# Query blocks scored between expert items, fewer filler matmuls, weights at a padded pitch and lookup tables made on the chip

### What is the reference?

```python
def peer(h, wq, subkeys, U, V):                      # PEER_TOPK = 16, PEER_NKEYS = 128
    def one(xb):                                     # 128 tokens
        q = (xb @ wq).reshape(PEER_BLOCK, PEER_HEADS, 2, PEER_DK)
        s = jnp.einsum("nhpk,pek->nhpe", q, subkeys)
        sv, si = lax.top_k(s, PEER_TOPK)
        cand = (sv[:, :, 0, :, None] + sv[:, :, 1, None, :]).reshape(PEER_BLOCK, PEER_HEADS, PEER_TOPK * PEER_TOPK)
        fv, fi = lax.top_k(cand, PEER_TOPK)
        i1 = jnp.take_along_axis(si[:, :, 0], fi // PEER_TOPK, axis=-1)
        i2 = jnp.take_along_axis(si[:, :, 1], fi % PEER_TOPK, axis=-1)
        idx = i1 * PEER_NKEYS + i2
        g = jax.nn.softmax(fv.astype(jnp.float32), axis=-1).astype(xb.dtype)
        act = jax.nn.gelu(jnp.einsum("nhed,nd->nhe", U[idx], xb), approximate=False)
        return jnp.einsum("nhe,nhed->nd", g * act, V[idx])
    return lax.map(one, hb).reshape(B, T, D)

for l in range(DEPTH):                               # DEPTH = 2
    # six modulation rows: silu(cond) @ mod_w[l] + mod_b[l]
    x = x + m[2] * mixer(modulate(rms_norm(x, norm1_g[l]), m[0], m[1]))
    x = x + m[5] * peer(modulate(rms_norm(x, norm2_g[l]), m[3], m[4]))
y = rms_norm(x, final_g)
```

### What was edited?

The third query block's product stays before item 0; its turn comes before item 1 and its scoring before item 2, and the gates of the second block go ahead of it on ScalarE. The fourth block's product is cut into two halves at items 7 and 8, its turn is at item 9 and its scoring at item 11. Ten fillers before the last items become five. The weights lie in memory with rows of 20 KB of which 16 KB are read. The loaded table has 1081 columns where it had 2047; the other selection matrices, the second halves of the cosines and the signed sines are made by GpSimd and VectorE from it. Left out of the diff: the host's code for the tables, the names of the views, and the unchanged copies to EXPAND, which now stand behind the new tables.

```diff
PIECE = KH * D
+PITCH = PIECE + D
 RING = 4
...
 _t = 0
-for _name, _n in (("ident", P), ("row_kind", 2 * ROWS), ("pair", P), ("cos", 3 * HD), ("sin", 3 * HD), ("mask", 2),
+for _name, _n in (("ident", P), ("row_kind", 2 * ROWS), ("cos", 3 * HD // 2), ("sin", 3 * HD // 2), ("mask", 2),
                   ("token_kind", 2 * WINDOW), ("pool", 4 * ROWS),
-                  ("shift", 2 * P), ("kmask", TOPK), ("band", 2 * ROWS), ("near_band", ROWS), ("near_head", 4),
-                  ("send", P), ("group", GROUPS),
+                  ("shift", 2 * ROWS), ("of_half", 2), ("send", GROUP), ("group", GROUPS),
                   ("iota", TOPK), ("rowat", TOPK),
-                  ("quarter", 4 * ROWS)):
+                  ("quarter", ROWS), ("of_quarter", 4)):
     TABLE[_name] = (_t, _n)
...
 TABLE_W = _t
-TABLE_EARLY = TABLE["pair"][0]
+TABLE_EARLY = TABLE["cos"][0]
+WIDE = {}
+_t = 0
+for _name, _n in (("pair", P), ("cos", 3 * HD), ("sin", 3 * HD), ("shift", 2 * P), ("kmask", TOPK), ("band", 2 * ROWS),
+                  ("near_band", ROWS), ("near_head", 4), ("of_eight", GROUP), ("send", P), ("quarter", 4 * ROWS)):
+    WIDE[_name] = (_t, _n)
+    _t += _n
+WIDE_W = _t
...
 SEND_AT = (2, 17, 29)
-ITEMS_AT = (2, 17, 29)
-FOURTH_AT = 5
-ROWS_AT = {1: 4, 3: 5, 5: 6}
+ITEMS_AT = (3, 17, 29)
+FOURTH_AT = {"query": 7, "turn": 9, "scores": 11}
+ROWS_AT = {1: 4, 4: 5, 6: 6}
 CONV_AT = 44
 ROW4_AT = 48
-BESIDE = [{("m1.0", 0): 6, ("m1.0", 1): 10, ("m1.1", 0): 15, ("m1.1", 1): 19, ("m0.5", 0): 24, ("m0.5", 1): 28,
+BESIDE = [{("m1.0", 0): 9, ("m1.0", 1): 12, ("m1.1", 0): 15, ("m1.1", 1): 19, ("m0.5", 0): 24, ("m0.5", 1): 28,
            ("m1.2", 0): 47},
...
 TAKE_AT = [{14: "m1.0", 23: "m1.1", 32: "m0.5"}, {22: "m1.5"}]
-CLOCK_AT = {APART - 4: 3, APART - 3: 2, APART - 2: 2, APART - 1: 2, APART: 1}
+CLOCK_AT = {APART - 4: 2, APART - 3: 1, APART - 2: 1, APART - 1: 1}
 ROW_TURN = {name: i for i, name in enumerate(("m0.1", "m0.4", "m1.1", "conv", "m1.4", "final"))}
...
                     sp.wait_ge(sem("v_used"), last_item(BUFFER[n]) + 1)
-                dst, src = piece_buffer(n), w_kv if n == PIECE0["kv"] else weights[n - (n > PIECE0["kv"]), :, :]
+                dst, src = piece_buffer(n), w_kv if n == PIECE0["kv"] else weights[n - (n > PIECE0["kv"]), :, 0:PIECE]
                 sp.dma_start(dst[:, 0:src.shape[1]], src).then_inc(ring_in[BUFFER[n]], 16)
...
             pool.wait_ge(sem("table_rest"), 16)
...
             pool.wait_ge(sem("hf_act"), KC // 2)
...
                 pool.tensor_copy(HT[:, :, row:row + n], HW[:, :, w:w + (n - 1) * step + 1:step]).then_inc(sem("own_turned"), 1)
+
+            of_cos, of_sin = (tab(name, 6, HD // 4) for name in ("cos", "sin"))
+            to_cos, to_sin = (MADE[:, WIDE[name][0]:WIDE[name][0] + 3 * HD].rearrange("p (a b c) -> p a b c", b=2, c=HD // 4) for name in ("cos", "sin"))
+            pool.tensor_copy(to_cos[:, :, 0, :], of_cos).then_inc(sem("turns_made"), 1)
+            pool.tensor_copy(to_cos[:, :, 1, :], of_cos).then_inc(sem("turns_made"), 1)
+            pool.tensor_scalar(to_sin[:, :, 0, :], of_sin, -1.0, None, ALU.mult).then_inc(sem("turns_made"), 1)
+            pool.tensor_copy(to_sin[:, :, 1, :], of_sin).then_inc(sem("turns_made"), 1)
+            for kind, k0, n in ((1, 0, NSAMPLE), (0, NSAMPLE, NPROMPT), (1, NALL, PAST)):
+                pool.tensor_copy(MASK[:, k0:k0 + n], MASKS[:, kind:kind + 1].to_broadcast([P, n])).then_inc(sem("mask_made"), 1)
+            pool.tensor_tensor(PAIR.rearrange("p (a b) -> p a b", a=2), IDENT[:, 0:ROWS].unsqueeze(1).to_broadcast([P, 2, ROWS]),
+                               IDENT[:, ROWS:P].unsqueeze(1).to_broadcast([P, 2, ROWS]), ALU.add).then_inc(sem("pair_made"), 1)
+            pool.tensor_tensor(QUARTER, tab("quarter").unsqueeze(1).to_broadcast([P, 4, ROWS]),
+                               tab("of_quarter").unsqueeze(2).to_broadcast([P, 4, ROWS]), ALU.mult).then_inc(sem("wide_made"), 1)
+            for j in range(2):
+                pool.tensor_tensor(SHIFT[:, j, :].rearrange("p (a b) -> p a b", a=2), tab("shift", 2, ROWS)[:, j:j + 1, :].to_broadcast([P, 2, ROWS]),
+                                   tab("of_half").unsqueeze(2).to_broadcast([P, 2, ROWS]), ALU.mult).then_inc(sem("wide_made"), 1)
+            pool.tensor_copy(SEND.rearrange("p (a b) -> p a b", b=TOPK), tab("send").unsqueeze(2).to_broadcast([P, GROUP, TOPK]))\
+                .then_inc(sem("wide_made"), 1)
+            pool.wait_ge(sem("pair_made"), 1)
...
             for i, (l, j, h, g) in enumerate(ITEMS[:APART]):
...
-            pe.wait_ge(sem("table_rest"), 16)
             pe.wait_ge(sem("pool_copied"), 1)
...
             pe.wait_ge(sem("q_copied"), 1)
+            pe.wait_ge(sem("pair_made"), 1)
+            pe.wait_ge(sem("wide_made"), 4)
             for g in range(2):
...
                 queries(2)
-                turn_queries(2)
-                key_scores(2)
                 for i in mine:
                     at = i - mine[0]
-                    if at == FOURTH_AT:
-                        queries(3)
+                    if at == 1:
+                        turn_queries(2)
+                    if at == 2:
+                        key_scores(2)
+                    if FOURTH_AT["query"] <= at < FOURTH_AT["query"] + 2:
+                        k0 = KH * (at - FOURTH_AT["query"])
+                        queries(3, range(k0, k0 + KH))
+                    if at == FOURTH_AT["turn"]:
                         turn_queries(3)
+                    if at == FOURTH_AT["scores"]:
                         key_scores(3)
...
-            act.wait_ge(sem("table_rest"), 16)
+            act.wait_ge(sem("bands_made"), 2)
             act.wait_ge(sem("max_made"), 1)
...
                 token_rows(3)
-                queries(2)
-                turn_queries(2)
-                key_scores(2)
                 gates(1)
...
                     at, s = i - mine[0], i % GATHERS
-                    if at == FOURTH_AT:
+                    if at == 1:
+                        queries(2)
+                    if at == 2:
+                        turn_queries(2)
+                    if at == 3:
+                        key_scores(2)
+                    if at == FOURTH_AT["turn"]:
                         queries(3)
+                    if at == FOURTH_AT["turn"] + 1:
                         turn_queries(3)
+                    if at == FOURTH_AT["scores"] + 1:
                         key_scores(3)
...
-            dve.wait_ge(sem("table_rest"), 16)
+            eight = IDENT.rearrange("p (a b) -> p a b", b=TOPK)
+            own.mark(V.tensor_reduce(KMASK, IDENT.rearrange("p (a b) -> p b a", b=TOPK), AX.X, ALU.add))
+            own.mark(V.tensor_reduce(OF_EIGHT, eight, AX.X, ALU.add))
+            own.mark(V.tensor_scalar(BAND, IDENT, 0.0, None, ALU.mult))
+            own.do(V.tensor_scalar(NEAR_BAND, IDENT[:, 0:ROWS], 0.0, None, ALU.mult))
+            V.tensor_copy(BAND[:, ROWS - GROUP:ROWS], OF_EIGHT).then_inc(sem("bands_made"), 1)
+            V.tensor_reduce(NEAR_BAND[:, OWN:OWN + NEAR], OF_EIGHT.rearrange("p (a b) -> p b a", b=NEAR), AX.X, ALU.add).then_inc(sem("bands_made"), 1)
+            own.do(V.tensor_reduce(NEAR_HEAD, OF_EIGHT.rearrange("p (a b) -> p a b", b=NEAR), AX.X, ALU.add))
             dve.wait_ge(sem("qk_squares"), 1)
...
+            dve.wait_ge(sem("turns_made"), 4)
             turns = [(QK[:, h:Q_SLOT:KVH, :], ROPE[:, h:Q_SLOT:KVH, :], COS[:, 0:2, :], SIN[:, 0:2, :]) for h in range(KVH)]
...
-        "weights": np.stack(stream), "w_kv": columns(w_in[:, q_w:q_w + kv_w]),
+        "weights": np.pad(np.stack(stream), ((0, 0), (0, 0), (0, PITCH - PIECE))), "w_kv": columns(w_in[:, q_w:q_w + kv_w]),
...
```

More of the change, by code:

```diff
@@ L223, in build_step @@
         TAB = sb("TAB", [P, TABLE_W])
+        MADE = sb("MADE", [P, WIDE_W])
         PAR = sb("PAR", [2 * NVEC, HALF])
@@ L267, in tab, with wide @@
             return view(TAB, at, *(dims or (n,)))
-        IDENT, PAIR, QUARTER = tab("ident"), tab("pair"), tab("quarter", 4, ROWS)
-        COS, SIN, MASKS = tab("cos", 3, HD), tab("sin", 3, HD), tab("mask")
+        def wide(name, *dims):
+            at, n = WIDE[name]
+            return view(MADE, at, *(dims or (n,)))
+        IDENT, PAIR, QUARTER = tab("ident"), wide("pair"), wide("quarter", 4, ROWS)
+        COS, SIN, MASKS = wide("cos", 3, HD), wide("sin", 3, HD), tab("mask")
         ROW_KIND, TOKEN_KIND = tab("row_kind", 2, ROWS), tab("token_kind", 2, WINDOW)
[L272 to L275, removed]
+        POOLA, SHIFT = tab("pool", 4, ROWS), wide("shift", 2, P)
+        KMASK, BAND, IOTA, ROWAT = wide("kmask"), wide("band"), tab("iota"), tab("rowat")
+        NEAR_BAND, NEAR_HEAD = wide("near_band"), wide("near_head")
+        SEND, OF_GROUP, OF_EIGHT = wide("send"), tab("group"), wide("of_eight")
         XA = view(AREA_A, 0, TILES, D)
@@ L396, in _ @@
             pool.wait_ge(sem("table_rest"), 16)
[L397 to L405, removed]
```

(37 more changed lines are left out.)

### Where does the old version spend its time?

How to read it: one execution, slowest core, us unless ns; L and a number is a source line. 1 busy time by engine, 2 the same in 40 slices (tenths; PEclk the granted TensorE clock), 3 DMA queues, 4 the chain that set the end, 5 groups by cost and what they waited for, 6 DMA issues and landing times.

```text
span 617.8 us, 5356 instructions; the slowest of 8 cores (608.4 to 617.8 us)
## 1 busy us (share of the span) xinstructions
PE 460.6 (75%) x1869; PEld 155.9 (25%) x1869; DVE 252.7 (41%) x760; ACT 162.5 (26%) x435; POOL 114.8 (19%) x119
## 2 busy tenths in 40 slices
PE   0989989876786478677368999668778578766695
PEld 0537443443131012111001233224333212111121
DVE  1220531264742455463333322011676466663442
ACT  4121241032331322321223220101332432422232
POOL 0012000003223212322122000000124323433330
PEclk9988778786687657666555689875767756755569
DMA  8999999999999998999999999999999799999990
GB/s 273 344 331 337 341 343 342 337 343 341 333 334 337 342 343 295 320 341 341 335 343 342 329 346 330 344 344 336 327 316 317 263 333 327 332 326 339 348 354 29
DMA packets 22973, 200.45 MB, mean 324 GB/s; under 512 B 2714, under 2 KB 3322, under 8 KB 4898
## 3 DMA queue, kind: packets, MB, share of 16 engines
q0 software_dynamic: 14416, 102.77, 49.9%
q1 hardware_dynamic: 8064, 97.06, 45.6%
q10 hardware_dynamic: 466, 0.27, 0.2%
HBM read 199.78 MB, written 0.31 MB: 324 GB/s over the span
## 4 chain that ended last, share of the span: by engine, by line
DMA 40%; PE 39%; DVE 10%; ACT 6%; issue 3%; SPq 1%; POOL 0%; DVEq 0%; ACTq 0%
DMA GBUF<-peer_uv,IDX 29%; PE PS L480 10%; PE PS L796 9%; DMA GBUF<-weights 6%; DMA RINGB<-weights 5%; PE PS L686 4%; DVE GBUF L1302 3%; PE PS L573 2%; PE PS L516 2%; PE PS L738 2%; PE PS L456 2%; PE PS L591 1%; PE PS L716 1%; ACT AREA_D L967 1%; PE PS L730 1%
## 5 line engine op out<-in xcount | busy, mean ns | idle before, releaser
L796 PE MATMUL PS<-GBUF,AREA_D 128*64 128x512 f32 x392 | 154.4, 898 | 97.7 <-ACT AREA_D L967 97.4
L429 POOL DMA_INDIRECT GBUF<-peer_uv,IDX x94 | 100.6, 1071 | 426.3 <-PE PS L796 216.5
L1302 DVE CUSTOM_DVE_ANT_0 GBUF<-GBUF,AREA_A 128x1024 f32<-128x1024 f32 x64 | 77.9, 1224 | 90.3 <-DMA GBUF<-peer_uv,IDX 90.1
L796 PEld LDWEIGHTS PS<-GBUF,AREA_D 128*64 128x64 f32 x392 | 27.8, 178 | 208.8 <-ACT AREA_D L967 186.5
L965 ACT ACTIVATE GEL<-DOT 128x1 f32<-128x1 f32 x98 | 19.7, 201 | 211.4 <-DVE DOT L1302 211.4
L480 PE MATMUL PS<-RINGB,CONDX 128*64 128x512 f32 x176 | 58.8, 828 | 0.1
L967 ACT ACTIVATE AREA_D<-TAB,GEL 128x64 f32<-128x64 f32 x98 | 34.1, 348 | 3.2
L1302 DVE CUSTOM_DVE_ANT_0 GBUF<-GBUF,AREA_B 128x1024 f32<-128x1024 f32 x16 | 19.6, 1227 | 34.1 <-DMA GBUF<-peer_uv,IDX 33.8
L1302 DVE CUSTOM_DVE_ANT_0 GBUF<-GBUF,AREA_C 128x1024 f32<-128x1024 f32 x16 | 19.5, 1225 | 26.4 <-DMA GBUF<-peer_uv,IDX 26.2
L966 ACT ACTIVATE GEL<-GEL,GATE 128x1 f32<-128x1 f32 x96 | 28.3, 294 | 3.1
L480 PE MATMUL PS<-RINGB,HT 128*64 128x512 f32 x96 | 23.9, 648 | 4.9 <-DMA RINGB<-weights 4.2
(11 more groups left out here) (206 smaller groups left out, 475.5 us busy)
## 6 DMA issues: line engine op xcount, KB each, us to landing
RINGB<-weights SPq DMA_DIRECT2D x27, 2048.0 KB, 31.2
GBUF<-weights SPq DMA_DIRECT2D x14, 2048.0 KB, 26.4
AREA_A<-weights SPq DMA_DIRECT2D x3, 2048.0 KB, 18.0
AREA_A<-x_all SPq DMA_DIRECT2D x3, 512.0 KB, 7.0
GBUF<-peer_uv,IDX POOLq DMA_INDIRECT x94, 14.2
RINGB<-w_kv SPq DMA_DIRECT2D x1, 1024.0 KB, 36.7
TAB<-table SPq DMA_DIRECT2D x1, 895.5 KB, 33.1
WPOOL<-w_pool SPq DMA_DIRECT2D x1, 256.0 KB, 32.4
```

Source lines behind the costliest of these rows:

```text
L429: pool.indirect_dma_start(out=GBUF[:, i % GATHERS, :], out_offset=None, in_=peer_uv, in_offset=bass.IndirectOffsetOnAxis(ap=rows, axis=0))\
L796: ins = T.matmul(half_rows(ACC_BANK, half), WM[:, i % GATHERS, :], GBUF[:, i % GATHERS, c0:c0 + HALF], start=at == 0, stop=i == mine[-1], ...
L1302: V.tensor_tensor_reduce(out=rows, in0=rows, in1=XB[g][:, 0, :], scale=1.0, scalar=0.0, op0=ALU.mult, op1=ALU.add, accum_out=DOT[:, i % GA ...
```

### How long did it take before?

| what | value |
|---|---|
| median of 3 runs | 622.41 us (621.84 to 624.02) |
| profiled execution | 619.6 us |
| its span, slowest core (7) | 617.8 us; the others 608.4 to 612.6 |
| granted TensorE clock, core 7 | 0.703 of full speed, mean |
| PE busy | 460.6 us (75%) |
| VectorE, ScalarE, GpSimd busy | 252.7, 162.5, 114.8 us |
| DMA | 200.45 MB, mean 324 GB/s |
| gathers (q0) | 102.77 MB, 49.9% of the 16 engines' span |
| weights and the rest (q1) | 97.06 MB, 45.6% |

### What was predicted before the run?

The core's DMA engines were taken to bound the kernel nearly everywhere; 1.4 us (bytes) + 3 us (gap) + 4.5 us (tail) = 8.9 us, from 622.4 to 613.5 us, range 607 to 619.5.

### What happened to the run time?

Faster: a run takes 1.5% less time than it did.

The kernel after takes 613.72 us (median of 4 runs, 612.86 to 614.46), the kernel before beside it 623.21 us. The ratio is 0.9849, 95% interval 0.9822 to 0.9875: faster by 9.5 us, where 8.9 us had been forecast.

The account below looks back on a forecast made before the run.

Parts of the forecast that it names:

- the tail: After the last weights arrive: taking out five fillers lets TensorE end some 5 us earlier, counted as 4.5 us.
- the pitch of the weights: Weight rows in memory at 20 KB: their rate should stay as it is, 0 us, with 3 us either way.
- a lower clock: TensorE's last items with fewer fillers: the some 5 us gained there were counted as only 4.5 us.
- The table: Late part of the loaded table: 895.5 KB becomes 412.5 KB, and the 483 KB saved are 1.4 us at 342 GB/s.
- The only danger that the prediction named: Weight reads at the new pitch: 6% slower on 284 us is 17 us, about 630 us; slower overall had chance 0.07.
- The order of the query blocks: Second layer's first items: moving the blocks' turns between items and halving the fourth block wins back 3 us of 4.6.
- that gap in the transfers: From 470 to 500 us, second layer's first items: gathers wait for buffers TensorE has not read, losing 4.6 us.

### Why the total was right, and which terms of it were wrong

The kernels were timed on two chips: the kernel before takes 617.5 us on the first and 624.0 us on the second. The change as a whole was timed twice, with ratios of 0.9849 and 0.9835.

The main cause of the 9.5 us is the tail. Ten filler matmuls, there only to keep TensorE's clock up, stood in front of its last items, and TensorE reached those items long after their data were there. With five instead of ten, and nothing else changed, the kernel before went from 617.5 to 612.0 us (ratio 0.9918), and with the ten put back the kernel after had a ratio of only 0.9912. From the start of the last dot product to TensorE's end it is 7.3 to 7.8 us, in the median of 8 cores, in every kernel profiled with ten fillers and 3.5 to 3.6 us in every one with five: 4 us. (The dot product is VectorE's part of an item, and its start tells when the item's gather has come.) The second cause is the pitch of the weights, some 3 us, which had been forecast at nothing.

- **The tail was sized at 4.5 us, and that step held.** It measured 4.0 us within the trace and 4 to 5.4 us in time. The argument was the right kind: not the sum of the fillers taken out, but the distance between the moment the last data were ready and the moment TensorE used them. It was read on core 7, where TensorE ended 6.9 us after the last weights were ready, the longest of the eight cores; the shortest had 3.9. The forecast took 0.5 us off for a lower clock. With five fillers in the kernel after, TensorE ended 1.3 to 1.5 us after the last weights on seven cores, at a granted clock of 1.00 over 600 to 605 us, and 2.7 us after them on the eighth, the slowest, at 0.66: there the clock took back more than 1 us.
- **The table was sized at 1.4 us from its bytes, and nothing speaks against it, but it was not run alone.** With packed weights and five fillers, the kernels that differ in the table and the order of the blocks together had their last dot start 1.0 us apart (596.8 and 595.8). With padded weights it was 1.2 us (601.6 and 600.4); these two differ also in the fillers, which stand behind the last gathers. What GpSimd and VectorE lose by making the tables lies inside these numbers and was not measured apart.
- **The pitch of the weights was the step that failed.** The prediction said: "The 20 KB pitch of the weights should leave their rate as it is; I give it 0, with an estimated 3 us either way." It gives some 3 us, the far end of that allowance: alone in the kernel before, 623.95 went to 620.72 us (ratio 0.9927, interval 0.990 to 0.9955) and the median core's span from 618.8 to 615.8 us. On both chips the last dot starts 3.0 us earlier with it, though each of these pairs differs also in the fillers or the order. The only danger that the prediction named, that rows at the new pitch come more slowly and the kernel takes about 630 us, had the sign wrong. A DMA share of 1.00 had been taken to mean that only fewer bytes, filled gaps or a shorter tail could pay; but that share went with 334.2 and with 341.9 GB/s, so it says that the engines are occupied, not that the bytes come as fast as they could. The Trainium skill bears on this, in "DMA: Bandwidth & Descriptors", section "Latency and other measured facts": it tells of HBM row pitches at large powers of two, 512 KiB and up, that cut the rate of 16 KiB rows, and of a few KiB of padding that restored it; it calls the reason, streams that fall on the same memory channels, an inference. Here the pitch was only 16 KB and the effect 0.3 to 1% of the rate, with the same sign. Why it acts here, no run shows. The traces narrow it down: the weights come in the same 8064 packets, and what shrinks over the whole span is the time of the gathers' packets (by 3 to 4 us, 309.8 to 305.9 on one chip and 307 to 304 on the other), while that of the weights' packets does not.
- **The order of the query blocks was over-sized: 3 us, where 1.5 us were measured by the medians, at most 2.6 are possible by the interval, and none is shown.** The prediction read on one core that from 470 to 500 us the gathers wait for buffers, and priced that gap in the transfers at 4.6 us. It was real there, at 289 GB/s, but the other seven cores of that execution moved 319 to 334 GB/s in the same 30 us. The low clock of that core does not explain it alone: it was 0.73 in this stretch (0.63 in the 30 us before) while two others had 0.66 and 0.67 and moved 328 and 333 GB/s, and with five fillers in the kernel before another core had 309 GB/s at 0.84. The new order lifts the mean of the 8 cores from 332 to 336 GB/s with padded weights and from 326 to 332 with packed ones (where the table differs, too), worth 0.4 and 0.6 us. With the old order put back alone, the last dot started at 592.6 us, where the kernel with the new order and ten fillers had 592.8; with the new order alone in the kernel before, the ratio was 0.998 (0.9958 to 1.0003). The mistake was to price a mechanism on the slowest core of one profile as if every execution had such a core.

So two wrong terms, one 3 us too low and one some 2 to 3 us too high, cancelled: that the total came within 1 us of the forecast is luck, and only the tail and the table carry it by their own reasons. By the medians of the last dot and of the tail the sum is 3.0 (pitch) + 1.1 (table and order) + 4.0 (tail) = 8.1 us, beside 8.3 us in the median core's span (618.8 to 610.5 us). The time itself fell by 9.9 us on the second chip, since it is the slowest core's, and that core stands closer to the others now: the largest span lay 3.3 us above the median one before and lies 1.4 us above it after. Which part does this is not settled; with the new order alone it is 2.4, with the pitch alone 2.3 us.

The profile of before came, by its rates, from the faster conditions: its median core has 611.4 us, near the 611.9 us of the kernel before on the chip where that takes 617.5 us, and far from 618.8 us on the other. That explains why its rates (338 GB/s in the mean of 8 cores, 35 to 120 us) are above those of the profile after (335.6) although the pitch makes them higher. That the two profiles were taken on different chips is inferred, not recorded.

### What carries over to other kernels?

Price the tail by the distance from the last data's readiness to their use, and look at it on every core; matmuls that only keep a clock up must end before the data arrive. Price a gap by its size on the median core over several cores, not on the one that lags in a single profile. Where transfers are busy all the time, try the row pitch in memory as a cheap experiment, and compare rates only between runs of the same chip.

### What did the runs show of the hardware?

- The same kernel took 617.5 us on one chip and 624.0 us on the other, with every core of the second slower: the span of the median core was 611.9 and 618.8 us, though the mean granted clock was no lower on the second (0.754 and 0.767). The difference between chips, 6.5 us or 1.1%, is larger than any single part of this change.
- Rows of 16 KB read at a pitch of 20 KB instead of 16 came 1% faster on one chip from 35 to 120 us (341.9 against 338.6 to 339.1 GB/s) and 0.3% faster on the other (335.1 against 334.2), with all 16 DMA engines busy in either case. Over 35 to 590 us, with the gathers beside them, all transfers together came 0.5% faster on both chips.
